# Layer norm of the even stage in chunks, and sample attention with the selected keys first

## The diff under test

In the even stage the gated branch is finished on DVE ahead of the last step of the convolution. The layer norm's subtraction, squares, scaling, SiLU and splits go chunk by chunk, and PE does the first halves (input chunks 0 to 3, from the gated branch) of output units 0 and 1 between the sums of the layer norm; the second halves wait for one chunk each. In sample attention the selected keys go ahead of the window keys, their copy out of PSUM moves from ACT to DVE, bias and mask are summed beforehand by POOL into `biasm`, the work on keys is woven differently on ACT and PE, and the 256 prompt columns of the output are split in round 3, so that only the 32 sample columns are left for the end. The core of the diff:

```diff
+                def mask_bias(i):
+                    if i > 0:
+                        pool.wait_ge(s_max, 2 * i - 1)
+                    mask = E4[:, 2, 14 * i:14 * i + 14].rearrange("p (j n) -> p j n", n=1).to_broadcast([P, 14, 64])
+                    pool.tensor_tensor(biasm[:, 64:960].rearrange("p (j k) -> p j k", k=64), bias[:, 64:960].rearrange("p (j k) -> p j k", k=64),
+                                       mask, ALU.add).then_inc(laid, 1)
                 pool.wait_ge(o_placed, 8)
                 pool.dma_start(spread[:, :, :], a["gcon"][0:96, G_SPREAD:G_SPREAD + 12 * P].rearrange("p (n q) -> p n q", q=P)).then_inc(late_landed, 16)
-                for kv in range(2):
-                    sequence(pool, 3, kv)
+                sequence(pool, 3, 0)
+                pool.wait_ge(s_small, 1)
+                pool.wait_ge(s_cmp, 3)
+                pool.tensor_copy(biasm[:, :].rearrange("p (j k) -> p j k", k=64)[:, 0:16:15, :],
+                                 bias[:, 0:PAST].rearrange("p (j k) -> p j k", k=64)[:, 0:16:15, :]).then_inc(laid, 1)
+                mask_bias(0)
+                sequence(pool, 3, 1)
                 for i in range(2):
                     keys_read(pool, i)
                     sequence(pool, 5 + 2 * i, 0)
+                    mask_bias(i + 1)
                     pool.wait_ge(s_pv, 2 * i + 1)
                     sequence(pool, 5 + 2 * i, 1)
+                mask_bias(3)
...
+                nc.scalar.preload_act_table(ACT.Silu)
+                for c in range(5):
+                    if c < 4:
+                        act.wait_ge(ln_ready, c + 1)
+                        nc.scalar.activation(tmp[:, 4 + c, :], acc[:, c, :], ACT.Silu, bias=vecB[:, 60 + c:61 + c],
+                                             scale=vecB[:, 56 + c:57 + c]).then_inc(lnact_done, 1)
+                    if c >= 1:
+                        act.wait_ge(lnact_done, c)
+                        nc.scalar.activation(hH[:, 3 + c, :], tmp[:, 3 + c, :], ACT.Copy).then_inc(mixhi_done, 1)
...
+                for i in range(3):
+                    square_keys(i + 1, 0)
+                    square_keys(i + 1, 1)
+                    take_keys(i + 1, 0)
+                    exps_of(i, 1)
+                    square_keys(i + 1, 2)
+                    take_weights(i, 1)
+                    take_weights(i, 2)
+                    square_keys(i + 1, 3)
                     exps_of(i, 0)
-                    if i < 3:
-                        square_keys(i + 1, 2)
-                        square_keys(i + 1, 3)
+                    square_keys(i + 1, 4)
+                    square_keys(i + 1, 5)
+                    take_keys(i + 1, 1)
                     take_weights(i, 0)
-                    if i < 3:
-                        take_keys(i + 1, 1)
-                    exps_of(i, 1)
-                    if i < 3:
-                        square_keys(i + 1, 4)
-                        square_keys(i + 1, 5)
-                    for k in range(1, 4):
-                        take_weights(i, k)
-                    if i < 3:
-                        roots(i + 1)
-                        take_keys(i + 1, 2)
-                        keep_scores(i + 1)
-                        take_roots(i + 1)
+                    take_weights(i, 3)
+                    roots(i + 1)
+                    take_key(i + 1, 2, 0)
+                    take_roots(i + 1)
+                    for j in range(1, 4):
+                        take_key(i + 1, 2, j)
+                act.wait_ge(s_scored, 12)
+                for h in range(2):
+                    nc.scalar.activation(hH[:, 4 * h:4 * h + 4, 0:NP_], zT[:, 4 * h:4 * h + 4, 0:NP_], ACT.Copy).then_inc(ohi_done, 1)
+                exps_of(3, 1)
+                take_weights(3, 1)
+                take_weights(3, 2)
+                exps_of(3, 0)
+                take_weights(3, 0)
+                take_weights(3, 3)
                 for u in range(2):
                     split_out(u)
                 act.wait_ge(s_o, 8)
-                for h in range(2):
-                    nc.scalar.activation(hH[:, 4 * h:4 * h + 4, :], zT[:, 4 * h:4 * h + 4, :], ACT.Copy).then_inc(ohi_done, 1)
+                nc.scalar.activation(hH[:, :, NP_:T], zT[:, 0:KD, NP_:T], ACT.Copy).then_inc(ohi_done, 1)
                 out_stage(OUT1, 4)
...
+                dve.wait_ge(tap_summed, 2 * CW)
+                for c in range(2):
+                    nc.vector.tensor_scalar(acc[:, 2 + c, 0:NP_], ps[:, 6, NP_ * c:NP_ * c + NP_], vecB[:, 54 + c:55 + c], None, ALU.add)
+                dve.wait_ge(own, seen[0])
+                nc.vector.tensor_copy(xtmp[:, 0, 0:1], acc[:, 1, 0:1]).then_inc(conv_ready, 1)
                 dve.wait_ge(mean_ready, 1)
                 link(nc.vector.tensor_scalar(rowt[:, 2, :], ps[:, 7, 0:T], 1.0 / AW, None, ALU.mult))
-                nc.vector.tensor_tensor(acc[:, :, :], acc[:, :, :], rowt[:, 2:3, :].to_broadcast([P, 4, T]), ALU.subtract).then_inc(centred, 1)
+                for c in range(4):
+                    nc.vector.tensor_tensor(acc[:, c, :], acc[:, c, :], rowt[:, 2, :], ALU.subtract).then_inc(centred, 1)
                 root(STAT_LN, 1.0 / AW)
-                nc.vector.tensor_tensor(acc[:, :, :], acc[:, :, :], rowt[:, 2:3, :].to_broadcast([P, 4, T]), ALU.mult).then_inc(ln_ready, 1)
-                dve.wait_ge(mixhi_done, 2)
-                nc.vector.tensor_tensor(hL[:, 4:8, :], tmp[:, 4:8, :], hH[:, 4:8, :].bitcast(F32), ALU.subtract).then_inc(mixed, 1)
+                dve.wait_ge(csq_done, 4)
+                for c in range(4):
+                    nc.vector.tensor_tensor(acc[:, c, :], acc[:, c, :], rowt[:, 2, :], ALU.mult).then_inc(ln_ready, 1)
+                for c in range(4):
+                    dve.wait_ge(mixhi_done, c + 2)
+                    nc.vector.tensor_tensor(hL[:, 4 + c, :], tmp[:, 4 + c, :], hH[:, 4 + c, :].bitcast(F32), ALU.subtract).then_inc(mixed, 1)
                 out_stage(1, OUT0)
...
+                def keep_scores(i):
+                    dve.wait_ge(s_scored, 3 * i + 2)
+                    if i > 0:
+                        dve.wait_ge(s_turned, turn_slot("weights", i - 1, 2) + 1)
+                    else:
+                        dve.wait_ge(s_summed, 6)
+                    nc.vector.tensor_copy(S[:, 0:PAST], ps[:, 0:2, :].rearrange("p b n -> p (b n)")).then_inc(s_kept, 1)
...
-                    dve.wait_ge(s_scored, 3 * i + 3)
-                    kept = mark(nc.vector.tensor_copy(S[:, 1056:1568], ps[:, 2, :]))
                     new_keys(i, 0)
                     new_keys(i, 1)
-                    dve.wait_ge(own, kept)
-                    normalise(i, 2)
+                    normalise(i, 0)
+                    normalise(i, 1)
+                    dve.wait_ge(laid, 13 + i)
+                    dve.wait_ge(s_mult, 3 * i + 2)
+                    link(nc.vector.tensor_tensor(S[:, 0:PAST], S[:, 0:PAST], biasm[:, :], ALU.add))
+                    link(nc.vector.tensor_reduce(smallS[:, 7:8], S[:, 0:1056], AX.X, ALU.max))
+                    nc.vector.tensor_scalar(smallS[:, 3:4], smallS[:, 7:8], -1.0, None, ALU.mult).then_inc(s_max, 1)
                     if i < 3:
                         sum_squares_of(i + 1, 0)
-                    dve.wait_ge(s_mult, 3 * i + 1)
-                    biased_ = mark(nc.vector.tensor_tensor(S[:, 1056:1568], S[:, 1056:1568], biasw[:, :], ALU.add))
-                    normalise(i, 0)
-                    dve.wait_ge(own, biased_)
-                    found = mark(nc.vector.tensor_reduce(smallS[:, 8:9], S[:, 1056:1600], AX.X, ALU.max))
-                    normalise(i, 1)
-                    dve.wait_ge(own, found)
+                        sum_squares_of(i + 1, 1)
+                    dve.wait_ge(s_scored, 3 * i + 3)
+                    link(nc.vector.tensor_copy(S[:, 1056:1568], ps[:, 2, :]))
+                    normalise(i, 2)
+                    dve.wait_ge(s_mult, 3 * i + 3)
+                    link(nc.vector.tensor_tensor(S[:, 1056:1568], S[:, 1056:1568], biasw[:, :], ALU.add))
+                    link(nc.vector.tensor_reduce(smallS[:, 8:9], S[:, 1056:1600], AX.X, ALU.max))
                     nc.vector.tensor_scalar(smallS[:, 4:5], smallS[:, 8:9], -1.0, None, ALU.mult).then_inc(s_max, 1)
-                    if i < 3:
-                        sum_squares_of(i + 1, 1)
-                    dve.wait_ge(s_mult, 3 * i + 3)
-                    link(nc.vector.tensor_tensor(S[:, 0:PAST], S[:, 0:PAST], bias[:, 0:PAST], ALU.add))
-                    dropped = S[:, 64:960].rearrange("p (j k) -> p j k", k=64)
-                    mask = E4[:, 2, 14 * i:14 * i + 14].rearrange("p (j n) -> p j n", n=1).to_broadcast([P, 14, 64])
-                    dve.wait_ge(s_cmp, 3)
-                    link(nc.vector.tensor_tensor(dropped, dropped, mask, ALU.add))
-                    link(nc.vector.tensor_reduce(smallS[:, 7:8], S[:, 0:1056], AX.X, ALU.max))
```

(151 more changed lines are left out.)

41 lines of the change are left out of this document (16 added, 25 removed).

## The computation

```python
def even_mix(...):                       # even layer, feed-forward halves before and after it
    u = gelu(zu); v = rmsnorm(gelu(zv), v_g)
    a_out = u * chunk_spatial_gate(v, ws, bs)
    conv = causal depthwise conv(31 taps) of glu, + cb        # 512 channels
    b_out = silu(layernorm(conv, ln_g, ln_b))
    out = concatenate([a_out, b_out]) @ w_out                 # 1024 -> 1024
...
def nsa_mix(...):                        # odd layer, sample tokens over 1024 cached keys
    o = gates[0] * o_cmp + gates[1] * o_sel + gates[2] * o_win
    # o_sel: softmax over cached keys less one dropped block of 64; o_win: over the last 512
    return o.reshape(B, T, 1024) @ w_out
```

## Baseline

| What | us |
|---|---|
| median of 3 runs (lowest, highest) | 1770.28 (1765.61, 1770.8) |
| profiled execution: its own time, its span | 1766.63, 1764.9 |
| PE busy in the span | 1591.1 (90%) |
| DVE, ACT, POOL busy | 823.3, 701.9, 201.7 |
| PE's share of the chain that ended last | 77% |
| last DVE tap of the convolution starts (chain of waits) | 430.29 |
| first product of the even output projection starts | 453.25 |
| value-weighing products L2287 of two successive rounds start | 1416.22, 1441.23 |
| first product of the odd output projection starts | 1497.42 |

### Profiler output for the unedited kernel

How to read it: one execution, slowest core, us unless ns; L and a number is a source line. 1 busy time by engine, 2 the same in 40 slices (tenths; PEclk the granted TensorE clock), 3 DMA queues, 4 the chain that set the end, 5 groups by cost and what they waited for, 6 DMA issues and landing times.

```text
span 1764.9 us, 31479 instructions
## 1 busy us (share of the span) xinstructions
PE 1591.1 (90%) x11896; PEld 1438.8 (82%) x11896; DVE 823.3 (47%) x1191; ACT 701.9 (40%) x866; POOL 201.7 (11%) x323
## 2 busy tenths in 40 slices
PE   4799999898789999889999799899988675899997
PEld 2499998796789998779999698888866453899996
DVE  0344443677354443354444432344337765544442
ACT  1333333441343333243333323466446774333332
POOL 6000000193020000000000000222230330000000
PEclk9699999999889999989999789899989998999999
DMA  9667668542167668756755453243562563255442
GB/s 266 212 225 227 223 225 267 168 143 85 50 207 226 224 219 264 231 191 214 222 177 166 151 166 95 79 111 100 181 224 88 158 199 113 72 167 166 154 161 93
DMA packets 269003, 304.77 MB, mean 173 GB/s; under 512 B 9945, under 2 KB 257857, under 8 KB 268792
## 3 DMA queue, kind: packets, MB, share of 16 engines
q1 hardware_dynamic: 260304, 274.96, 49.2%
q0 software_dynamic: 8624, 28.77, 4.9%
HBM read 300.51 MB, written 11.92 MB: 177 GB/s over the span
## 4 chain that ended last, share of the span: by engine, by line
PE 77%; DVE 9%; DMA 7%; ACT 5%; issue 2%; SPq 0%; DVEq 0%; POOL 0%; ACTq 0%; POOLq 0%
PE ps L1834 12%; PE ps L1835 11%; PE ps L1838 11%; PE ps L2050 7%; PE ps L1816 7%; PE ps L1817 6%; PE ps L1818 6%; PE ps L1848 4%; DMA raw<-in_ffn_w_dram 3%; DMA ada<-in_ada_w_dram 2%; PE ps L2034 2%; PE ps L1863 1%; ACT wH L759 1%; DVE wL L1182 1%; PE ps L2147 1%
## 5 line engine op out<-in xcount | busy, mean ns | idle before, releaser
L1182 DVE TENSOR_TENSOR wL<-raw,wH 128x2048 fp32r<-128x2048 f32 (+2 forms) x176 | 365.7, 2078 | 423.1 <-ACT wH L759 423.0
L759 ACT ACTIVATE wH<-raw 128x2048 fp32r<-128x2048 f32 (+2 forms) x176 | 306.1, 1739 | 631.2 <-PE ps L1838 297.1
L1834 PE MATMUL ps<-hL,wH 128*128 128x288 f32 x1008 | 278.9, 304 | 17.1 <-DVE hL L1376 9.2
L1835 PE MATMUL ps<-hH,wH 128*128 128x288 f32 x1008 | 274.2, 298 | 0.0
L1816 PE MATMUL ps<-hH,wL 128*128 128x288 f32 x816 | 250.3, 307 | 12.7 <-DVE hL L1239 12.7
L1818 PE MATMUL ps<-hH,wH 128*128 128x288 f32 x816 | 246.2, 302 | 0.0
L1817 PE MATMUL ps<-hL,wH 128*128 128x288 f32 x816 | 246.1, 302 | 0.0
L1834 PEld LDWEIGHTS ps<-hL,wH 128*128 128x128 f32 x1008 | 192.0, 191 | 31.7 <-issue 13.6
L1834 PE MATMUL ps<-hidL,wH 128*128 128x288 f32 x704 | 194.4, 303 | 0.9 <-ACT wH L759 0.9
L1835 PEld LDWEIGHTS ps<-hH,wH 128*128 128x128 f32 x1008 | 191.9, 190 | 0.2
L1835 PE MATMUL ps<-hidH,wH 128*128 128x288 f32 x704 | 190.1, 296 | 0.0
(11 more groups left out here) (380 smaller groups left out, 1913.2 us busy)
## 6 DMA issues: line engine op xcount, KB each, us to landing
raw<-in_ffn_w_dram SPq DMA_DIRECT2D x88, 1024.0 KB, 5.2
ada<-in_ada_w_dram SPq DMA_DIRECT2D x72, 1024.0 KB, 5.2
raw<-in_ffn_w_dram SPq DMA_DIRECT2D x32, 768.0 KB, 4.7
raw<-in_ffn_w_dram SPq DMA_DIRECT2D x32, 640.0 KB, 5.0
craw<-in_cache_cmp_kv_dram SPq DMA_DIRECT2D x64, 256.0 KB, 3.6
raw<-in_nsa_w_in_dram SPq DMA_DIRECT2D x10, 1024.0 KB, 5.3
raw<-in_even_w_in_dram SPq DMA_DIRECT2D x8, 1024.0 KB, 5.4
kvp<-in_cache_sel_kv_dram POOLq DMA_DIRECT2D x64, 128.0 KB, 3.4
```

The costliest lines, as they stand in the source:

```text
L759: nc.scalar.activation(wH[parity][:, 0:k * UW], raw[parity][:, 0:k * UW], ACT.Copy).then_inc(hi_done, 1)
L1182: nc.vector.tensor_tensor(wL[parity][:, 0:k * UW], raw[parity][:, 0:k * UW], wH[parity][:, 0:k * UW].bitcast(F32), ALU.subtract).then_inc( ...
L1834: nc.tensor.matmul(ps[:, banks + t, 0:T], wH[parity][:, c:c + P], L[:, k, :], start=first and k == k0, stop=False)
L1835: nc.tensor.matmul(ps[:, banks + t, 0:T], wH[parity][:, c:c + P], H[:, k, :], start=False, stop=False)
```

## A guess before measuring

PE was taken as busiest but waiting on chains through DVE and ACT. Even stage 4 to 5 us, rounds 6, end 4 and 6 sum to 20 to 21 us: 1770 becomes 1750 us, range 1740 to 1762.

## On the chip

The kernel now needs 1.4% less time.

| | before | after |
|---|---|---|
| median (lowest, highest), 4 runs each | 1770.54 us (1765.61, 1771.04) | 1744.62 us (1740.72, 1748.34) |
| span of the profiled execution | 1764.9 us | 1739.0 us |

The ratio is 0.9864 with a 95% interval of 0.9835 to 0.9894, so the kernel became faster by 19 to 29 us. Forecast were 1750 us and a range of 1740 to 1762.

A forecast was written before the change was run, and what follows sets the result against it.

The forecast's parts named there:

- Even stage: 4 to 5 us: Between the taps and the projection: net gain of 4 to 5 us from filling PE's idle time, less the exposed mean.
- the moved halves: Even stage: two halves of output units move 6.4 us of PE work into idle time ahead of the projection.
- working chunk by chunk: Even stage, layer norm: silu and splits done in chunks should give about 2 us more.
- the sum for the mean: Even stage, layer norm: formerly hidden behind the gated branch, now exposed; sized like the sum of squares, 4.01 us.
- The feared hold-up: Even stage: the first half, slow at the low clock, may hold the sum of squares back; no separate size given.
- The new weaving can bring a round to 22 or 23 us, 6 us in all: Sample attention: rounds of 25.0 us fall to some 22 or 23, counted as 2 us in each of three.
- End: 10 us: End of sample attention: 4 us from the shorter exponential and the mask, 6 us from splits taken off the path.
- The early split: Ahead of the odd projection: only a small split stays before the first product, low parts run beside the products; 6 us.
- The other 4 us: End of sample attention: last exponential over 544 columns for 1056, work behind it about halved, mask off the path; 4 us.
- The feared way to end slower: Sample attention: POOL's bias and mask sums or late value loads delay every round by 4 us; about 1776 us, slower 0.03.

The follow-up runs named there:

- a run that kept them early: The changed kernel with ACT's copies of the second chunk's turned keys ahead of its squares of the window keys; 1730.34 us, ratio 0.9792.

## Looking back

### Why the prediction was right in its total, though not in its terms

The kernel became 25.9 us faster (1770.54 to 1744.62 us, ratio 0.9864, interval 0.9835 to 0.9894); forecast were 20 to 21 us and 1750 us. The main cause is the even stage: of the 21.8 us that the change is worth in the two profiled executions, 14.1 come from there. TensorE now does 48 of the projection's products inside the layer norm, where it had stood idle; with these put behind the layer norm again and all else as changed, the even stage took 146.7 us, where four executions with the changed code took 138.6 to 139.8, and the kernel took 1753.7 us. The second cause is the early split of attention's output, worth 6.2 us on the path: without it the kernel took 1752.4 us. The remaining 4.0 us between the two profiled executions arose ahead of all changed code, and are chance.

- "Even stage: 4 to 5 us" was too small by a factor of three. It was added up from 6.4 us for the moved halves and 2 us for working chunk by chunk, less 4.0 us for the sum for the mean, which would no longer be hidden. The mechanism was right, and so was the gain of the moved halves: 6.6 us measured in the window behind the layer norm. The chunks gave 3.7 us: from the end of the sum of squares to the first product that needs the layer norm there are 5.5 us where there were 9.2. The loss was half as large: I took the sum for the mean at 4.01 us, the length of the sum of squares at the low clock, but it takes 2.18 us, and the trace of the kernel before already had it, hidden, at 2.21 us: TensorE comes straight from the convolution and has its full clock. The feared hold-up did not come either: at full clock the first half makes way for the sum of squares at 434.1 us, within half a microsecond of the end of the last square.
- Two gains were left out of the sum. I kept the gated branch's 5.4 us on the path. In the changed kernel DVE finishes it while TensorE still works on the convolution (421.1 to 426.6 us, the convolution ends at 427.8). DVE has the time because the norm of the gate's values is summed after 5 convolution taps and not after 31: before, DVE stood idle for 5.68 us until that sum came, and after it does not, so its own taps end at 421.1 in place of 430.7 us, 5.7 us earlier if both are counted from the norm ahead. The wait in the kernel before:

```profile
408.57 0.46 DVE L1295 TENSOR_SCALAR rowt<-ps 128x288 f32<-128x288 f32 x1 [5.68 <-PE ps L1938]
```

With the branch put back behind the convolution the kernel took 1748.9 us, and the even stage 142.8 us, 3.0 to 4.2 more. The second gain hangs on the first: with the branch gone from between the two sums TensorE is no longer idle for 6.2 us ahead of the sum of squares, and this sum fell from 4.0 to 2.0 us. The moved products are not needed for that: with them behind the layer norm it took 2.2 us. Against these stand 1.2 us by which the sum for the mean starts later, as DVE now waits for TensorE at the end of the convolution. The measured terms, 6.6 + 3.7 + 5.4 + 2.0 - 2.2 - 1.2, come within 0.2 us of the 14.1 us.
- "The new weaving can bring a round to 22 or 23 us, 6 us in all" was wrong in sign: the three rounds took 79.7 us in place of 75.0, and two whole rounds between turned outputs 54.0 in place of 50.0. I reasoned from busy times, none of which was full, and did not read ACT's new order against TensorE's. TensorE gets its two PSUM banks back only when ACT copies them, and ACT now squares two blocks of keys first; TensorE stood idle for 3.4 us in the second round, and then worked for 6.2 us at a granted clock of 0.53, which brought the round's mean from 1.00 to 0.87. With these copies moved ahead of the squares, and nothing else changed, the rounds took 21.7 us each, 14.5 us less for the three, and the kernel 1730.3 us. So the new weaving was good for 75.0 - 65.3 = 9.8 us, and one place in ACT's program turned it into a loss of 4.7.
- "End: 10 us" came out in size, 9.1 us from the normalisation of scores that begins round 3 to the projection, but only one of its two terms came as forecast. The early split was to give 6 us and gave 6.2, from the last turned output to the first product. The other 4 us were to come from a shorter last exponential with half the work behind it, and from the mask off the path. The last exponential did become shorter, but the chain of waits still runs through the longer one of 1.28 us over the selected keys, and from its start to the last turned output it now takes 10.7 us in place of 10.1. What was gained lies ahead of it: the window keys' addition and maximum and the mask, 0.7, 0.7 and 1.1 us on DVE before, no longer stand between the turned output of round 2 and that exponential, and the time between these two fell from 9.1 to 6.5 us. Between the turned outputs of rounds 2 and 3, which are the same work in both kernels, 2.0 us were gained, half of the 4 that were forecast. Behind the first product of the projection 1.1 us was lost again; the reason is not known, and the splits are not shown to be it, as this stretch took 268.2 us both with them back at the end and in a run that kept them early.
- A gain of 4.4 us between prompt attention and the normalisation of scores that begins round 0 was not in the sum. A part of it may be only the cut, since round 0 now begins with other keys, but up to the turned output of round 0 there are 4.6 us too (43.7 for 48.3); where it comes from was not tried.
- The misses had opposite signs: to the 20.5 us of the forecast the even stage adds 9.6, the rounds take 10.7 away, the 4.4 us left out come on top, and 2.0 us are lost at the end and behind it. That makes 21.8 us, so the total was near by luck and not because its terms held. The feared way to end slower, GpSimd's sum of bias and mask or late value loads holding up the rounds, did not happen: no engine waited for that sum in the trace, and the experiment with shorter rounds left it in place.

### What to carry to other kernels

Independent products put into a wait of TensorE gain the time of the moved work, here 6.4 us with nothing lost; that they also keep the clock up for what follows is not shown here, since the shorter wait did it without them. Look for the price of a step in the trace as it stands, even where it is hidden: the sum for the mean was there at 2.21 us, and was guessed at 4.01. When work is woven anew on several engines, busy times say only what is possible: write down for each small shared buffer (here two PSUM banks) which instruction frees it, and what stands ahead of that instruction in its engine's program. Here one such wait cost 2.5 us of idle time in a round and 2.7 us more in slow products.

### What the runs showed of the hardware

- The sum behind 6.2 us of idle time on TensorE took 4.0 us (the kernel before), and the one behind 1.5 us of it took 2.2 us, as at full clock (moved products behind the layer norm). Behind 3.2 us of it (gated branch behind the convolution) the clock fell late: the products started 0.13 us apart for the first 1 us, and then 0.24 us apart for 3.5 us, though TensorE was busy all the time.
- With the even stage's part alone, the three unchanged rounds took 25.02, 25.03 and 26.10 us, and the granted clock in the third was 0.87, with TensorE busy for 20.8 us in it and for 18.3 in the second. The longer rounds of the changed kernel are not of this kind: between turned outputs they take 26.8 to 26.9 and 27.2 us in its own execution, with the attention part alone and with the output split at the end. Why the third round fell out of line was not found.
- In these rounds GpSimd needs 1.70 us for an addition over 128x896 elements that took DVE 1.09 us. In the one round in which it overlapped DVE's addition of the window's bias, that one took 0.97 in place of 0.69 us.
- A table load on ACT took 1.28 us, and the activation behind it started 0.01 us after it (1419.88 to 1421.17 us).
